# Two Transformer blocks on one core: token sums moved to VectorE, a logarithm ahead of the first exponential, value products begun on the rounded part

## The edit

It has four parts. In both attentions a product with v waits for the rounded probabilities alone, and for their rest only in front of the matmul that reads it; in the differential attention that matmul comes last of the three. In the gate-and-up stage the sum s1 and its rest move from POOL to DVE, the weight sums go ahead of the rest of s2, and ACT computes the first silu ahead of the rounding of the sums. In the differential attention the root of the second group is split: the logarithm stands ahead of the first exponential of the next head and the inverse root behind it (before, both stood behind the second). In the last head the rests of four output weight tiles are made one query block later.

```diff
--- before.py
+++ after.py
@@ -1324,10 +1324,11 @@
                     c0 = max(kt - 4 * g, 0) * P
                     if kt == 0:
                         pe.wait_ge(s["o_read"], i * 4 + h * 2 + g + 1)
-                    pe.wait_ge(s["pt_lo"], n + 3)
+                    pe.wait_ge(s["pt_hi"], n + 1)
                     out = ps[O_BANK][:, c0:HALF]
                     hi, lo = turned_hi(g, kt)[:, c0:HALF], turned_lo(g, kt)[:, c0:HALF]
                     pe.matmul(out, v_of(h, kt), hi, start=(kt == 0), stop=False)
+                    pe.wait_ge(s["pt_lo"], n + 3)
                     pe.matmul(out, v_of(h, kt), lo, start=False, stop=(kt == nkt[g] - 1)).then_inc(s["pv_done"], 1)
 
                 def body(i, more):
@@ -1589,7 +1590,7 @@
     SUMMED = ("u", "v", "c22", "up1", "hid1", "c21", "hid2")
     EVICTED = ("p1", "silu1", "silu2")
 
-    PREPARED = ("h7", "s3", "s2", "s4", "s2_lo", "hid1", "s4_lo", "hid2", "s3_lo")
+    PREPARED = ("h7", "s3", "s2", "s4", "s2_lo", "s1", "hid1", "s4_lo", "hid2", "s1_lo", "s3_lo")
 
     def __init__(self, ph, core, place, mix_at, hid_dram):
         self.core, self.hid_dram = core, hid_dram
@@ -1621,7 +1622,7 @@
         quadrant = lambda t, k: tuple(x[:, 4 * k:4 * k + 4, t * HALF:(t + 1) * HALF] for x in (core.hh, core.hl))
         self.a = {q: (x[0][:, :, :], x[1][:, :, :]) for q, x in S.items()}
         self.a.update(p1=quadrant(0, 0), p2=quadrant(0, 1), p4=quadrant(1, 1), p7=quadrant(1, 0))
-        names = "loaded t hi lo done summed evicted stored1 stored2 prepared s_hi s_lo_pool"
+        names = "loaded t hi lo done summed evicted stored1 stored2 prepared s_hi"
         self.s = {n: ph.sem(f"q_{n}") for n in names.split()}
 
     def nth(self, i, q):
@@ -2006,12 +2007,6 @@
                 difference(t - 2, 2 * t - 7)
         whole_rows(6)
         qp.rest_w(pool, 1, "p1")
-        pool.wait_ge(s_whole, NT + 1)
-        pool.wait_ge(qp.s["prepared"], qp.prepared("h7"))
-        pool.tensor_tensor(s1, whole21, whole22, ALU.add).then_inc(qp.s["s_lo_pool"], 1)
-        pool.wait_ge(qp.s["s_hi"], 3)
-        pool.tensor_tensor(qp.a["p5"][1], qp.s_raw["p5"][:, :, :], qp.a["p5"][0].bitcast(F32), ALU.subtract)\
-            .then_inc(qp.s["s_lo_pool"], 1)
         for q in qp.ORDER[1:]:
             qp.rest_w(pool, 1, q)
         for q in qp.ORDER[:5]:
@@ -2088,16 +2083,17 @@
             act.activation(qp.a[q][0], src, ACT.Copy).then_inc(qp.s["s_hi"], 1)
 
         qp.round_w(act, 1, "p1")
+        silu(0)
         act.wait_ge(qp.s["prepared"], qp.prepared("s2"))
         round_s("p6", qp.s_raw["p6"][:, :, :])
         act.wait_ge(qp.s["prepared"], qp.prepared("s4"))
         round_s("p3", qp.s_raw["p3"][:, :, :])
-        act.wait_ge(qp.s["s_lo_pool"], 1)
-        round_s("p5", qp.s_raw["p5"][:, :, :])
-        silu(0)
-        for q in qp.ORDER[1:4]:
+        for q in qp.ORDER[1:3]:
             qp.round_w(act, 1, q)
         silu(1)
+        act.wait_ge(qp.s["prepared"], qp.prepared("s1"))
+        round_s("p5", qp.s_raw["p5"][:, :, :])
+        qp.round_w(act, 1, "p7")
         act.wait_ge(ws.piece_done, 8)
         act.activation(by_token_tile(qp.a["p7"][0]), whole11, ACT.Copy).then_inc(qp.s["s_hi"], 1)
         qp.round_w(act, 1, "p2")
@@ -2292,12 +2288,14 @@
             dve.tensor_tensor(by_token_tile(qp.a[q][1]), src, by_token_tile(qp.a[q][0].bitcast(F32)), ALU.subtract)\
                .then_inc(qp.s["prepared"], 1)
 
+        qp.sums_of_weights(dve, 1)
         dve.wait_ge(qp.s["prepared"], qp.prepared("s4"))
         rest_s("p6", s2, 1)
-        qp.sums_of_weights(dve, 1)
+        sum_of_tokens("h7", s1, whole21, whole22, ALU.add)
         gated(0)
         rest_s("p3", s4, 2)
         gated(1)
+        rest_s("p5", s1, 3)
         rest_s("p7", whole11, 4)
 
         def tile(i, between=nothing):
@@ -2440,8 +2438,7 @@
                         pe.wait_ge(qp.s["evicted"], 2)
                         pe.wait_ge(qp.s["prepared"], qp.prepared("s2_lo"))
                     if q == "p5":
-                        pe.wait_ge(qp.s["s_lo_pool"], 2)
-                        pe.wait_ge(qp.s["prepared"], qp.prepared("hid2"))
+                        pe.wait_ge(qp.s["prepared"], qp.prepared("s1_lo"))
                     if q == "p7":
                         pe.wait_ge(qp.s["prepared"], qp.prepared("s3_lo"))
                     if q == "p3":
@@ -2867,8 +2864,8 @@
                             .then_inc(s["scaled"], 1)
                         if qb == 4 and more:
                             ws.subtract_lo(pool, h + 1, "q")
-                        if qb in (1, 2, 3, 4) and not more:
-                            out_w_lo(qb - 1)
+                        if qb in (2, 3, 4, 5) and not more:
+                            out_w_lo(qb - 2)
                         if qb == 6 and not more:
                             feature_lo(0)
 
@@ -2978,10 +2975,12 @@
                         act.wait_ge(s["o_stored"], 16 * (2 * h + g) + 16)
                     act.activation(rt[:, :], ps[O_BANK[g]][:, :], ACT.Square).then_inc(s["o_copied"], 1)
 
-                def rstd(h, g):
+                def log_of_mean(h, g):
                     act.wait_ge(s["ss_done"], 2 * h + g + 1)
                     act.activation(rt[:, :], ps[SS_BANK[g]][:, :], ACT.Ln, scale=1.0 / P, bias=core.eps[:, 1:2])\
                        .then_inc(s["ln"], 1)
+
+                def inverse_root(h, g):
                     act.wait_ge(s["ln"], 2 * h + g + 2)
                     act.activation(rt[:, :], rt[:, :], ACT.Exp, scale=-0.5).then_inc(s["rstd"], 1)
 
@@ -3037,6 +3036,8 @@
                     pieces = ended(z_and_v if more else z_alone)
                     for slot in range(16):
                         p = pieces.get(slot)
+                        if slot == 0 and tail:
+                            log_of_mean(h - 1, 1)
                         if slot < 15:
                             prob(h, slot // 2, slot % 2)
 
@@ -3044,8 +3045,8 @@
                             first_split("q1")
                         if slot == 2 and not tail:
                             next_v(1)
-                        if slot == 1 and tail:
-                            rstd(h - 1, 1)
+                        if slot == 0 and tail:
+                            inverse_root(h - 1, 1)
                         if p in (5, 6):
                             z_copy(h, p - 5)
                         elif p is not None:
@@ -3089,7 +3090,8 @@
                             output(h, 0)
                             square(h, 0)
                         if n == 12:
-                            rstd(h, 0)
+                            log_of_mean(h, 0)
+                            inverse_root(h, 0)
 
                 def next_v(h):
                     ws.round_hi(act, h, "v")
@@ -3165,7 +3167,8 @@
                 heads(act, scores, values, next_v)
                 output(LAST, 1)
                 square(LAST, 1, kept=True)
-                rstd(LAST, 1)
+                log_of_mean(LAST, 1)
+                inverse_root(LAST, 1)
                 last_feature_hi(1)
 
                 def out_squares(t, o, n):
@@ -3520,11 +3523,12 @@
                     g, kt = n // NKT, n % NKT
                     if kt == 0:
                         pe.wait_ge(s[f"prob{g}"], h * 8 + 9)
-                    pe.wait_ge(s["pt_lo"], STEPS * h + n + 1 + TURNS)
+                    pe.wait_ge(s["pt_hi"], STEPS * h + n + 1)
                     out = ps[O_BANK[g]][:, :]
                     pe.matmul(out, v[0][:, kt, :], turned_hi(n), start=(kt == 0), stop=False)
-                    pe.matmul(out, v[0][:, kt, :], turned_lo(n), start=False, stop=False)
-                    pe.matmul(out, v[1][:, kt, :], turned_hi(n), start=False, stop=(kt == NKT - 1))\
+                    pe.matmul(out, v[1][:, kt, :], turned_hi(n), start=False, stop=False)
+                    pe.wait_ge(s["pt_lo"], STEPS * h + n + 1 + TURNS)
+                    pe.matmul(out, v[0][:, kt, :], turned_lo(n), start=False, stop=(kt == NKT - 1))\
                       .then_inc(s["pv_done"], 1)
 
                 def squares(h, g):
```

## What the kernel has to compute

```python
def fox_mixer(q, k, v, f_logit, b_f):            # 8 heads of 64
    s = jnp.einsum('bhqd,bhkd->bhqk', qb, kh) + Fb[..., None] - F[:, :, None, :]
    s = jnp.where(kpos[None, :] <= qpos[:, None], s, -jnp.inf)
    p = jax.nn.softmax(s, axis=-1)
    return jnp.einsum('bhqk,bhkd->bhqd', p, vh)
...
    h = rmsnorm(x, ln2[l])
    gate, up = jnp.split(jnp.einsum('btd,df->btf', h, w_gu[l]), 2, axis=-1)
    x = x + jnp.einsum('btf,fd->btd', jax.nn.silu(gate) * up, w_down[l])
...
def diff_attend(q, k, v, lam):                   # 8 heads, two softmaxes each
    s = jnp.einsum('bqhzd,bkhzd->bhzqk', q, k).astype(jnp.float32)
    p = jax.nn.softmax(s, axis=-1)
    a = p[:, :, 0] - lam * p[:, :, 1]
    return jnp.einsum('bhqk,bkhe->bqhe', a.astype(v.dtype), v)
...
def finish(o, z):
    of = of * lax.rsqrt(jnp.mean(of * of, axis=-1, keepdims=True) + SUBLN_EPS)
    of = of * subln_gain.astype(jnp.float32) * (1.0 - lambda_init)
    return (of.reshape(B, L, D).astype(z.dtype) * jax.nn.silu(z)) @ w_out
```

## The kernel as it stood

| what | us |
|---|---|
| time before, median of 3 runs | 2188.84 (2182.88 to 2191.28) |
| the profiled execution: its time | 2185.56 |
| the profiled execution: its span | 2183.8 |
| PE busy | 2085.9 (96%) |
| DVE busy | 1402.1 (64%) |
| ACT busy | 1046.3 (48%) |
| POOL busy | 770.6 (35%) |
| mean granted PE clock | 0.984 of full speed |
| PE waits in front of L1330 for the rest of the first attention's probabilities | 3.3 in 6 waits |
| PE waits in front of L2545 for exponentials (L2996) | 11.9 in 14 waits, 10.2 of it in the last head (1960 to 2110) |
| matmuls of 512 columns at L1718, from 611.5 to 614.1 | 0.63 each, 0.43 apart |
| token sum on POOL (L2011), 128x2048 | 5.58 |
| next token sum on DVE (L2278), 128x2048, from 602.3 | 2.29 |

### Profiler output for the unedited kernel

The page is one execution under the profiler, slowest core; times in us unless marked ns, Lnnn a source line. Parts: engine busy times, 40 slices in busy tenths (PEclk is TensorE's granted clock), DMA queues, the critical chain, the costliest instruction groups (busy, mean ns, idle before and its releaser), DMA issues. The chain is left out here.

```text
span 2183.8 us, 29337 instructions
## 1 busy us (share of the span) xinstructions
PE 2085.9 (96%) x9996; PEld 1697.8 (78%) x9996; DVE 1402.1 (64%) x1872; ACT 1046.3 (48%) x1677; POOL 770.6 (35%) x505
## 2 busy tenths in 40 slices
PE   6999999979989999999999989999999999999798
PEld 4887877757778888888887868777878787877687
DVE  4545656556587655575455578776867777786863
ACT  4434545554242332322234255666666656666641
POOL 2212232275455554444444532222312222221520
PEclk9999999989999999999999999999999999999899
DMA  3110000023224333236445621101011110102222
GB/s 121 44 39 30 23 17 29 29 104 118 78 97 144 115 115 115 89 104 218 154 146 180 213 81 39 54 24 43 31 36 43 38 38 29 53 24 82 111 73 91
DMA packets 59365, 175.51 MB, mean 80 GB/s; under 512 B 7568, under 2 KB 7984, under 8 KB 59168
## 3 DMA queue, kind: packets, MB, share of 16 engines
q1 hardware_dynamic: 55728, 161.81, 21.5%
q0 software_dynamic: 3568, 12.81, 1.9%
HBM read 144.44 MB, written 29.89 MB: 80 GB/s over the span
## 5 line engine op out<-in xcount | busy, mean ns | idle before, releaser
L2996 ACT ACTIVATE diff_probs<-psum,diff_neg_max 128x1280 f32<-128x1280 f32 x128 | 170.2, 1330 | 123.4 <-DVE diff_neg_max L3226 122.1
L3226 DVE TENSOR_REDUCE diff_neg_max<-psum 128x1 f32<-128x1280 f32 x128 | 189.5, 1487 | 49.9 <-PE psum L2546 49.8
L2605 PE MATMUL psum<-h_hi,w_hi 128*128 128x512 f32 x480 | 193.2, 402 | 7.8 <-DVE h_lo L1566 4.7
L2606 PE MATMUL psum<-h_lo,w_hi 128*128 128x512 f32 x480 | 190.3, 396 | 0.0
L2607 PE MATMUL psum<-h_hi,w_lo 128*128 128x512 f32 x480 | 189.4, 395 | 0.0
L2866 POOL TENSOR_SCALAR diff_probs<-diff_probs,diff_recip 128x1280 f32<-128x1280 f32 x64 | 85.7, 1339 | 269.9 <-DVE diff_probs L3243 269.9
L2274 DVE TENSOR_TENSOR down_a_lo<-down_feat,down_a_hi 128x512 fp32r<-128x512 f32 x42 | 102.5, 2442 | 114.1 <-ACT down_a_hi L2175 112.3
L395 PE MATMUL psum<-h_hi,w_hi 128*128 128x512 f32 x368 | 153.3, 417 | 3.5 <-POOL w_lo L384 1.4
L2545 PE MATMUL psum<-diff_k_hi_lo,diff_q_hi_twice 128*128 128x512 f32 (+1 forms) x384 | 143.8, 374 | 12.1 <-ACT diff_probs L2996 11.9
L1694 POOL TENSOR_TENSOR gu_p_lo<-gu_p_whole,gu_p_hi 128x512 fp32r<-128x512 f32 x84 | 123.2, 1488 | 78.8 <-ACT gu_p_hi L1686 78.8
L396 PE MATMUL psum<-h_lo,w_hi 128*128 128x512 f32 x368 | 145.9, 396 | 0.0
(11 more groups left out here) (454 smaller groups left out, 5667.4 us busy)
## 6 DMA issues: line engine op xcount, KB each, us to landing
down_w_raw<-in_w_down SPq DMA_DIRECT2D x44, 512.0 KB, 3.6
gu_w_next<-in_w_gu SPq DMA_DIRECT2D x42, 512.0 KB, 4.3
w_whole<-in_da_w_in SPq DMA_DIRECT2D x30, 512.0 KB, 3.5
gu_ada_w<-in_ada_w SPq DMA_DIRECT2D x24, 512.0 KB, 3.8
w_whole<-in_w_in SPq DMA_DIRECT2D x23, 512.0 KB, 3.5
kept_hid<-gu_hid SPq DMA_DIRECT2D x44, 256.0 KB, 2.2
down_feat<-kept_hid SPq DMA_DIRECT2D x44, 256.0 KB, 4.1
diff_rope_half<-in_rope SPq DMA_DIRECT2D x17, 512.0 KB, 4.1
```

Source lines behind the costliest of these rows:

```text
L2605: pe.matmul(out, wh, rh, start=(k == 0), stop=False)
L2606: pe.matmul(out, wh, rl, start=False, stop=False)
L2996: act.activation(dst, core.psum[:, 1536 * z:1536 * z + NKEY], ACT.Exp, bias=nm[:, qb % 2, z:z + 1], accum_out=rs[:, qb % 2, z:z + 1]).then ...
L3226: dve.tensor_reduce(nm[:, qb % 2, z:z + 1], core.psum[:, 1536 * z:1536 * z + NKEY], AX.X, ALU.max, negate=True).then_inc(s[f"max{z}"], 1)
```

## Timing with the edit

Faster: a run takes 1.1% less time than it did.

| | us |
|---|---|
| before, median over the runs beside the changed kernel | 2185.86 (2181.82 to 2191.28) |
| changed kernel, median of 4 runs | 2165.82 (2162.14 to 2167.35) |
| ratio, after to before | 0.989, 95% interval 0.9872 to 0.9908 |
| the profiled executions | 2185.56 before, 2165.3 after |

The account below looks back on a forecast made before the run. PE was taken to bound the kernel, busy 2085.9 of 2183.8 us, so only waits before its products could be regained. The terms summed to about 16.5 us, 15.5 after new waits: 2173 us, range 2166 to 2182.

Parts of the forecast that it names:

- gate-and-up setup: Weight-product stage before its first tile: p6 starts right behind p1, p5 waits at most 0.5 us; about 6.5 us saved.
- products with v in the differential attention: 29 waits for the second rest, 11.6 us in sum; two products cover 0.46 us of each; 7 us counted.
- the same edit in the first attention: Products with v in the first attention, waiting for the rest only where it is read: 1 us.
- the late weight rests of the last head: Last head of the differential attention: the later weight rests were to give 0 to 1 us.
- lost to new waits: No place named: a little of the gain lost again to new waits, from about 16.5 to 15.5 us.
- the root's term: Differential attention: PE's six logarithm waits, 3.1 us, go; first exponential ends about 2.6 us later; 2 us counted.
- the feared loss: Differential attention: the log holds back the first exponential and scores by 2 us in each of seven heads.

## Afterwards

### Why the prediction was wrong in its size: the root was worth over three times its term

What was forecast was the direction and a gain of about 16 us from 2188.84, with 2173 us and a range of 2166 to 2182; the median was 2165.82 us. That is 0.2 us below the range, less than the runs differ among themselves (2162.14 to 2167.35). Of the 7.2 us between forecast and median, 3.0 are the kernel before, which took 2185.86 us beside the changed kernel instead of 2188.84; the gain was 4.2 us larger than forecast, 20.0 between the medians.

The kernel is faster because PE waits less in three places: the new place of the root and of the last weight rests gave 9.4 us, the products with v 6.2 us and the gate-and-up setup 5.5 us. A late transfer in the down projection, which is not the change's, took 2.8 us back. The profiled executions differ by 20.3 us. Where these come from, by the starts of the same matmuls in both traces and by putting parts back:

| part | forecast | measured |
|---|---|---|
| gate-and-up setup | 6.5 | 5.5 (5.1 to 6.0 over the whole stage, in five kernels that have it) |
| products with v in the differential attention | 7 | 6.2 |
| the same edit in the first attention | 1 | 1.1 here, but about 0 in four of five later traces that have it |
| the root's order | 2 | 6.9 put back alone, 8.9 made alone |
| the late weight rests of the last head | 0 to 1 | 1.2 put back alone, 2.3 with the root back |
| root and weight rests together | 2 to 3 | 9.4 both put back |
| lost to new waits | -1 | -2.8 in the down projection, not the change's |

**The step that failed is the root's term.** It was sized as the 3.1 us of PE's listed waits for the logarithm, less about 1 us for a first exponential that would end 2.6 us later. It measured 6.9 us with the old order put back and 8.9 us with the new order made alone. Both halves of the term were off, and the last head was left out.

First, a listed wait understates the hole it makes. Consecutive matmuls of 512 columns start 0.23 us apart but are listed with 0.39 us each, so the idle time is counted from an end that lies beyond the next start. Around a wait listed with 0.52 us, in a middle head of the kernel before, the starts were 0.90 us apart and then 0.34 us. That is 0.78 us for each of six heads, 4.7 us; with the new order of the root alone put on the kernel before, the middle heads gained 5.0 us, and with the old order alone put back in the changed kernel they lost 4.8 us. The Trainium skill, page "Perfetto Trace Analysis", section "Tensor Engine Instruction (MATMUL, LD_WEIGHTS)", says that the profiler estimates a matmul's end and does not observe it. No run here shows how the end is made; what the trace shows is 0.39 us listed against 0.23 us from start to start.

Second, the feared loss did not come. The first exponential of a middle head does start later, 4.37 us behind the start of ACT's preceding weight rounding (1804.68 to 1809.05) instead of 1.86 us (1914.46 to 1916.32). But the score that needs its bank starts at 1810.74, 0.36 us behind the exponential's end at 1810.38, with a piece of projection ahead of it, and PE lists no wait there. In exchange the third exponential no longer stands behind both table loads: it starts 8.95 us behind that rounding's start (1804.68 to 1813.63), where it used to take 10.92 us (1914.46 to 1925.38).

Third, the last head. Of the five projection pieces that fill PE between a head's scores only two are left in it, so a late exponential shows as a long wait. Before, its third exponential started 9.9 us after the first maximum (2012.95 to 2022.85), in the changed kernel 7.4 us (1998.35 to 2005.76). Two waits, of 2.4 and 2.7 us, stood in its scores before, each followed by a stretch at 1.2 GHz; in the changed kernel they are 1.2 and 0.5 us, without one. The first is the root's: it is 2.5 us with the root alone put back, and 1.2 us with the root alone made. The second is the weight rests': it is 2.6 us with these alone put back, and 2.7 us with the root alone made. The forecast spoke of the last head only for the weight rests, 0 to 1 us; root and weight rests together gave it 4.4 us, of 5.6 in all. Here is that stretch in both kernels (us, then busy us and instructions of PE, weight loads, DVE, ACT and POOL, then PE's granted clock as a share of 2.4 GHz), before and after:

```profile
2012.00:2068.00 56.00, 43.89 (x166) 33.54 (x165) 45.16 (x46) 35.99 (x50) 23.48 (x14) 0.82 0.37 138
```

```profile
1997.00:2048.00 51.00, 41.84 (x168) 31.93 (x168) 43.48 (x46) 36.39 (x51) 22.96 (x14) 0.87 0.42 155
```

The mean granted clock rises from 0.82 to 0.87, and about the same work (166 and 168 matmuls) fits into 5 us less.

**The weight rests** mattered through DVE. POOL's rest of a weight tile (2.84 us) was issued just ahead of DVE's multiplication of the normalised output with silu of z, and this took 2.77 us; one block later it took 0.69 us. In every one of the four kernels with the early place it is 2.76 to 2.77 us, whatever the root's place, and in every one of the four others 0.69 us. The Trainium skill, page "SBUF — State Buffer", section "Who interferes with whom", says that a DVE instruction with two SBUF inputs and a GpSimd one that reads SBUF exclude each other, and that the second to issue is blocked until the first ends. The trace agrees: POOL's instruction ran from 2013.13 to 2015.97 us and DVE's, started in its record at 2013.74, ended at 2016.51. With the early place put back alone the last head lost 1.2 us; with the root late as well the weight rests' place decides 2.3 us there.

**The products with v** came near their 7 us, with 6.2 us lost when the old order was put back, but partly by luck. The forecast let two products cover 0.46 us of each wait. The first seven heads have four waits each, listed in the kernel before with about 0.2, 0.4, 0.8 and 0.2 us. The first two are gone, and each gave 0.39 to 0.48 us from start to start, 0.9 us together where 0.6 are listed. The last two are the larger part of the 11.6 us and by the forecast's rule would have given 0.7 us a head; they gave nothing: they stand in front of the third product with the same 0.8 and 0.2 us (14 waits, 7.4 us). There DVE makes the rest behind two differences of the next keys, so its end does not move when PE does two products first. What the last two waits did not give, the first two and some time elsewhere in the heads nearly made up.

**The gate-and-up stage** came nearly as forecast. With POOL's token sum gone, DVE's first token sum took 2.29 us instead of 6.57, and ACT's silu no longer stood behind the rounding of the sums. The first product, p1, started at 606.35 us instead of 610.35 (1.2 us of this came from earlier stretches), and the next, p6, right behind it. The forecast allowed the third, p5, at most 0.5 us of waiting; it waited 1.9 us. Three DVE items, which overlap POOL's weight rests in time, took 3.38, 2.79 and 2.79 us instead of 2.29, and the matmuls behind this wait ran at the lower clock again. Setup and first tile gave 5.5 us instead of 6.5, and with the setup put back all of it was lost.

**What stays open.** The first attention's edit shows 1.1 us behind 455 us in this execution and 1.2 us in one other, and between -0.4 and 0.1 in four others; it was not tried alone. Of the last head's 5.6 us, about 1 us is explained by no part put back. The loss of 2.8 us in the down projection came with a feature transfer that released ACT late; it shows in three of seven kernels, one of them with the old stage, and its cause was not followed up.

### What to carry to other kernels

Size a wait of PE by the starts of the matmuls on both sides of it, not by the idle time listed: the waits of 0.5 us cost half again as much here. Then ask what sets its end: where the awaited engine's own queue does, as in the last steps of each head, work that PE does first gains nothing. Price an engine's long chore (two table loads and a logarithm) against the slack of each place it can stand in, and do it separately for the last pass of a loop, where the filler work is gone. An item of POOL moved by one block changed the length of a DVE instruction fourfold here (2.77 to 0.69 us).

### What the runs showed of the hardware

- A ScalarE table load took 1.28 us wherever it stood. Two loads, a logarithm and an inverse root ran back to back in 3.9 us of ACT's time before (1921.55 to 1925.47); with the first exponential between them in the changed kernel, each has the same length to 0.01 us.
- In the last head's scores PE ran at 1.2 GHz behind waits of 2.4, 2.7 and 2.2 us before and of 2.2 us in the changed kernel, but not behind one of 1.2 us at 2010.55, nor, with the root put back, behind one of 2.46 us at 2017.82: the length of a wait alone did not decide it. At that level successive matmuls started 0.43 us apart instead of 0.23, so such a wait cost more than its length.
- The first 455 us took 1.9 to 5.6 us longer in the six experiments' profiles than in those of the kernel before and the changed kernel. Five of the six have the changed kernel's code there and one that of the kernel before, so runs are better compared stretch by stretch.
